# Sums of squares in four 32-column groups, and three blocks on the first half's rows

## The diff under test

- The squares of the input rows are kept in `m[:, k]`, one slot for each row, instead of four slots in `t1`.
- Sums of four rows go to four groups of 32 output columns of the array (`four_sums`), with `ones[:, 0:32]`; two such groups of four make a half. Each of the four stripes of 32 partitions of PSUM then holds the sum of two rows. ScalarE copies them to `t1` (`sums_copied`), and one full fp32 matmul against ones adds them up (`joined`); the root's scale is divided by 32.
- In the first half three blocks take the rows, the third from its fifth row on beside the two others, and its first four rows in one go before; the sums and the join stand between the products. In the second half the third block's rows are spread among those of the others.
- VectorE's order: the low weights of the fourth block come before the reciprocal of the post norm's second half, and the reciprocal of the first half of the input norm comes behind all rows of the second half.
- In the MLP's first blocks the second tile is evicted directly behind the first, ahead of the first's low part. The fifth block's `begin` waits for two evictions in place of three (there only).

```diff
@@ -275,6 +270,10 @@
 
             return (G[0][:, 0:BANK], G[0][:, BANK:], G[1][:, 0:BANK], G[1][:, BANK:], ST[:, 0:BANK], ST[:, BANK:],
                     PO[:], PV[:])[n]
+
+        def squared_row(k, cols, half):
+
+            return m[:, k, tokens(cols, half, cols[0])]
 
         def chunks(ap):
             return ap.rearrange("p (c t) -> p c t", t=CH)
@@ -525,15 +524,24 @@
 
             def stat_root(s, cols, half=None):
 
-                if s % 2 == 0:
-                    act.wait_ge(sq_used, sq_base(s) + KT * ((half or 0) + 1))
+                if s == 0:
+                    act.wait_ge(sq_used, KT)
+                elif s % 2 == 0:
+                    act.wait_ge(sum_joined, s - 2 + half + 1)
                 else:
                     act.wait_ge(post_sum, s + (half or 0))
                 if s >= 1:
                     act.wait_ge(rstd_ready, stat_count(s - 1, 1 if s == 9 else half))
                 pieces = part(cols, half)
-                nc.scalar.activation(rms[:, tokens(cols, half)], ST[:, pieces[0][2]:pieces[-1][3]], ACT.Sqrt, scale=1.0 / D,
-                                     bias=eps_t[:, 0:1]).then_inc(rms_ready, 1)
+                nc.scalar.activation(rms[:, tokens(cols, half)], ST[:, pieces[0][2]:pieces[-1][3]], ACT.Sqrt,
+                                     scale=1.0 / D if s == 0 or s % 2 else 1.0 / (32 * D), bias=eps_t[:, 0:1])\
+                    .then_inc(rms_ready, 1)
+
+            def sums_copied(s, cols, half):
+
+                act.wait_ge(sq_used, sq_base(s) + KT * (half + 1))
+                (_, _, p0, p1), = part(cols, half)
+                nc.scalar.activation(t1[:, half, 0:p1 - p0], ST[:, p0:p1], ACT.Copy).then_inc(sums_out, 1)
 
             def post_squares(b0, i, cols, layer, n):
 
@@ -572,11 +580,8 @@
 
                 def input_square(k, half):
 
-                    c = tokens(cols, half)
-                    if k + KT * half >= 4:
-                        act.wait_ge(sq_used, sq_base(s) + KT * half + k - 3)
-                    r, o = square_slot(k, half)
-                    nc.scalar.activation(t1[:, r, o:o + c.stop - c.start], hres[:, k, c], ACT.Square).then_inc(sq_ready, 1)
+                    nc.scalar.activation(squared_row(k, cols, half), hres[:, k, tokens(cols, half)], ACT.Square)\
+                        .then_inc(sq_ready, 1)
 
                 for j in range(HELD, KT):
                     half_square_of(j, 0)
@@ -599,9 +604,13 @@
                 stat_root(s - 1, cols, 1)
                 for k in range(7, KT + 2):
                     input_row(k, 0)
-                stat_root(s, cols, 0)
                 for k in range(KT + 2):
                     input_row(k, 1)
+                    if k == 1:
+                        sums_copied(s, cols, 0)
+                    if k == 3:
+                        stat_root(s, cols, 0)
+                sums_copied(s, cols, 1)
                 stat_root(s, cols, 1)
 
             def mlp(layer, cols, i, pre):
@@ -966,14 +975,14 @@
                 add_square(i, 6, cols, 1)
                 low_w(new + 2)
                 input_rows((6, 7), 0)
-                stat_recip(s, cols, 1)
                 low_x(i + 1, *pre, KT - 1, cols, 0)
                 low_w(new + 3)
-                stat_recip(s + 1, cols, 0)
+                stat_recip(s, cols, 1)
                 dve.wait_ge(rstd_ready, stat_count(s, 1))
                 scaled(0, 1)
                 input_rows(range(KT), 1)
                 low_x(i + 1, *pre, KT - 1, cols, 1)
+                stat_recip(s + 1, cols, 0)
                 stat_recip(s + 1, cols, 1)
                 dve.wait_ge(rstd_ready, stat_count(s + 1, 1))
 
@@ -1000,7 +1009,7 @@
                                                     tile(ah[f % 2], j, slice(0, w)).bitcast(F32), ALU.subtract)\
                                 .then_inc(a_ready, 1)
 
-                        def up(b, j, s4):
+                        def evict(b, j, s4):
                             dve.wait_ge(block_done, b + 1)
 
                             if n0 or c or not isinstance(j, int) or j >= 2:
@@ -1013,10 +1022,17 @@
                                                                       rstd[:, s % 2, cols[0] + o.start:cols[0] + o.stop],
                                                                       ALU.max, ALU.mult)
                             last.then_inc(tile_out, 1)
+
+                        def up(b, j, s4):
+                            evict(b, j, s4)
                             low(j, s4)
                         if c == 0:
                             for j in range(8):
-                                up(b0 + UP[c] + j, j, (b0 + UP[c] + j) % 4)
+                                if j != 1:
+                                    evict(b0 + UP[c] + j, j, (b0 + UP[c] + j) % 4)
+                                if j == 0:
+                                    evict(b0 + UP[c] + 1, 1, (b0 + UP[c] + 1) % 4)
+                                low(j, (b0 + UP[c] + j) % 4)
                         else:
                             blocks(dve, b0 + UP[c], 8, up)
                     if 1 <= c < FF_CHUNKS:
@@ -1378,20 +1394,31 @@
 
         @block.tensor
         def _(pe):
-            def stat_tile(s, k, cols, half=None):
-
-                if k == 0 and s >= 1:
-                    pe.wait_ge(rms_ready, stat_count(s - 1, half))
-                pe.wait_ge(sq_ready, sq_base(s) + KT * (half or 0) + k + 1)
-                for t0, t1_, p0, p1 in part(cols, half):
-                    if s == 0:
-                        squares = sq[:, k % 2, t0:t1_]
-                    else:
-                        r, o = square_slot(k, half)
-                        squares = t1[:, r, o:o + t1_ - t0]
-                    last = nc.tensor.matmul(ST[:, p0:p1], ones, squares, start=k == 0, stop=k == KT - 1,
+            def first_sum(k):
+
+                pe.wait_ge(sq_ready, k + 1)
+                for t0, t1_, p0, p1 in part(ALL):
+                    last = nc.tensor.matmul(ST[:, p0:p1], ones, sq[:, k % 2, t0:t1_], start=k == 0, stop=k == KT - 1,
                                             skip_group_check=True)
                 last.then_inc(sq_used, 1)
+
+            def four_sums(s, g, cols, half):
+
+                if g == 0:
+                    pe.wait_ge(rms_ready, stat_count(s - 1, half))
+                (_, _, p0, p1), = part(cols, half)
+                pe.wait_ge(sq_ready, sq_base(s) + KT * half + 4 * g + 4)
+                for r in range(4):
+                    k = 4 * g + r
+                    last = nc.tensor.matmul(ST[32 * r:32 * r + 32, p0:p1], ones[:, 0:32], squared_row(k, cols, half),
+                                            start=g == 0, stop=g == 1, skip_group_check=True)
+                last.then_inc(sq_used, 4)
+
+            def joined(s, cols, half):
+
+                (_, _, p0, p1), = part(cols, half)
+                pe.wait_ge(sums_out, s - 2 + half + 1)
+                nc.tensor.matmul(ST[:, p0:p1], ones, t1[:, half, 0:p1 - p0], start=True, stop=True).then_inc(sum_joined, 1)
 
             def post_stat(s, cols, half=None):
 
@@ -1419,11 +1446,11 @@
                             last_of[0] = nc.tensor.matmul(to[:, p0:p1], wt[:, w, ws], xt[:, k, t0 - off:t1_ - off],
                                                           start=k == 0 and q == 0, stop=k == KT - 1 and q == 2)
 
-            def begin(b):
+            def begin(b, fifth=False):
 
                 pe.wait_ge(lo_ready, b + 1)
                 if not isinstance(b, int) or b >= 2:
-                    pe.wait_ge(tile_out, b - 1)
+                    pe.wait_ge(tile_out, b - (2 if fifth else 1))
 
             def first_blocks(i, b0, hi, lo, cols):
 
@@ -1438,30 +1465,55 @@
                 def start(j):
                     pe.wait_ge(lo_ready, b0 + j + 1)
                     pe.wait_ge(tile_out, b0 + j - 3)
-                for half in range(2):
-                    if half == 0:
-                        start(0)
-                        start(1)
-                    for k in range(KT):
-                        pe.wait_ge(x_ready, x_base(i + 1) + KT * half + k + 1)
-                        if k >= 2:
-                            stat_tile(s, k - 2, cols, half)
-                        for j in range(2):
-                            rows(j, [k], half)
-                            if half and k == KT - 1:
-                                last_of[0].then_inc(block_done, 1)
-                        if k == 4 and half == 0:
-                            post_stat(s - 1, cols, 1)
-                    stat_tile(s, KT - 2, cols, half)
-                    stat_tile(s, KT - 1, cols, half)
-                    for j in range(2, HELD):
-                        if half == 0:
-                            start(j)
-                        else:
-                            pe.wait_ge(rms_ready, stat_count(s, j - 2))
-                        rows(j, range(KT), half)
-                        if half:
```

(58 more changed lines are left out.)

## The computation

```python
def _rmsnorm(x, g):
    xf = x.astype(jnp.float32)
    y = xf * lax.rsqrt(jnp.mean(xf * xf, axis=-1, keepdims=True) + RMS_EPS)
    return (y * g.astype(jnp.float32)).astype(x.dtype)
...
        hres = hres + _rmsnorm(m, norm_g[i, 1])
        h = _rmsnorm(hres, norm_g[i, 2])
        hres = hres + _rmsnorm(_sqrelu_mlp(h, w_up[i], w_down[i]), norm_g[i, 3])
```

## Baseline

| | |
|---|---|
| median of 3 runs | 1647.27 us (1646.14 to 1649.56) |
| profiled execution | 1647.33 us, its span 1645.5 us |
| mean granted clock of TensorE | 0.988 |
| TensorE matmul busy | 1566.9 us (95%) |
| VectorE busy | 785.6 us (48%) |
| ScalarE busy | 620.9 us (38%) |
| GpSimd busy | 530.4 us (32%) |
| sums of squares of input rows at the four junctions (line 1392) | 128 records, 378 ns median |

### Profiler output for the unedited kernel

One profiled execution on the slowest core, in us unless ns is written; L12 is line 12 of the kernel. 1 busy time (PEld: TensorE's weight loads), 2 busy tenths in 40 slices (PEclk: granted clock), 3 DMA queues, 4 the chain that ended last, 5 costly groups with the idle time before them and its releaser, 6 DMA issues.

```text
span 1645.5 us, 31409 instructions
## 1 busy us (share of the span) xinstructions
PE 1566.9 (95%) x12656; PEld 1404.8 (85%) x12656; DVE 785.6 (48%) x1368; ACT 620.9 (38%) x1135; POOL 530.4 (32%) x235
## 2 busy tenths in 40 slices
PE   7999998999999999999999999999999989999895
PEld 6898988999999999999989888888889867777764
DVE  4444443744232231565446642332316799566655
ACT  5566664443232232432224532322324534433321
POOL 3222222044444444134430344444441244450010
PEclk9999999999999999999999999999999999999998
DMA  5121121222222322222222222323222222200001
GB/s 183 53 65 52 53 65 52 65 90 90 90 91 93 99 92 90 78 77 90 91 88 78 77 90 93 100 90 100 92 92 76 64 81 87 90 16 3 3 27 51
DMA packets 35401, 125.66 MB, mean 76 GB/s; under 512 B 3920, under 2 KB 4048, under 8 KB 35280
## 3 DMA queue, kind: packets, MB, share of 16 engines
q1 hardware_dynamic: 35280, 123.90, 23.5%
HBM read 121.79 MB, written 2.10 MB: 75 GB/s over the span
## 4 chain that ended last, share of the span: by engine, by line
PE 70%; DVE 11%; issue 2%; ACT 2%; DVEq 0%; ACTq 0%
PE G L1419 59%; PE G L1689 3%; PE ST L1689 2%; PE ST L1392 2%; PE PV L1689 1%; PE PO L1689 1%; DVE rstd L867 1%; DVE acc L1323 1%; DVE wlo L906 1%; DVE t L1173 0%; DVE z L1176 0%; DVE m L926 0%; ACT rms L535 0%; DVE z L1165 0%; PE PO L1419 0%
## 5 line engine op out<-in xcount | busy, mean ns | idle before, releaser
L462 POOL TENSOR_TENSOR wlo<-raw,whi 128x1024 fp32r<-128x1024 f32 x209 | 507.1, 2427 | 1073.7 <-ACT whi L511 632.9
L1419 PE MATMUL G<-xh,whi 128*128 128x258 f32 (+3 forms) x1504 | 372.0, 310 | 11.7 <-DVE t L1012 6.9
L1419 PE MATMUL G<-xl,whi 128*128 128x258 f32 (+3 forms) x1504 | 358.6, 301 | 0.0
L1419 PE MATMUL G<-xh,wlo 128*128 128x258 f32 (+3 forms) x1504 | 356.8, 300 | 0.0
L1419 PE MATMUL G<-ah,whi 128*128 128x256 f32 (+2 forms) x1024 | 278.5, 313 | 4.7 <-DVE al L1148 2.9
L1419 PE MATMUL G<-al,whi 128*128 128x256 f32 (+2 forms) x1024 | 276.9, 311 | 0.0
L1419 PE MATMUL G<-ah,wlo 128*128 128x256 f32 (+2 forms) x1024 | 276.9, 311 | 0.0
L521 ACT ACTIVATE whi<-raw 128x1024 fp32r<-128x1024 f32 x112 | 118.7, 1060 | 418.8 <-PE G L1419 414.7
L1419 PEld LDWEIGHTS G<-xh,whi 128*128 128x128 f32 x1504 | 244.4, 189 | 30.5 <-issue 11.5
L1419 PEld LDWEIGHTS G<-xh,wlo 128*128 128x128 f32 x1504 | 244.9, 189 | 9.7
L1419 PEld LDWEIGHTS G<-xl,whi 128*128 128x128 f32 x1504 | 243.8, 189 | 10.7
(11 more groups left out here) (306 smaller groups left out, 2021.0 us busy)
## 6 DMA issues: line engine op xcount, KB each, us to landing
raw<-weights_dram SPq DMA_DIRECT2D x225, 512.0 KB, 3.5
hres<-xT_dram SPq DMA_DIRECT2D x8, 264.0 KB, 6.2
out_dram<-hres SPq DMA_DIRECT2D x8, 256.0 KB, 2.1
con<-consts_dram SPq DMA_DIRECT2D x1, 512.0 KB, 7.4
mat<-mats_dram SPq DMA_DIRECT2D x1, 512.0 KB, 8.2
con<-consts_dram SPq DMA_DIRECT2D x1, 392.0 KB, 5.7
vec<-vecs_dram SPq DMA_DIRECT2D x1, 203.0 KB, 2.5
```

The costliest lines, as they stand in the source:

```text
L462: nc.gpsimd.tensor_tensor(wlo[:, s], raw[:, s % 2], whi[:, s].bitcast(F32), ALU.subtract)\
L1419: last_of[0] = nc.tensor.matmul(to[:, p0:p1], wt[:, w, ws], xt[:, k, t0 - off:t1_ - off], start=k == 0 and q == 0, stop=k == KT - 1 and q ...
```

## A guess before measuring

The prediction took TensorE to bound the kernel at four junctions between products. Two MLP junctions at 5 us and two others at 1 us sum to 12 us: 1635.5 us, range 1627 to 1642 us.

## Measured

Run time stayed within half a per cent, down by 0.15%.

| | before | after |
|---|---|---|
| median | 1647.52 us (16 runs, 1646.14 to 1650.46) | 1645.05 us (16 runs, 1642.15 to 1649.20) |
| ratio to before, 95% interval | | 0.9985 [0.9978, 0.9992] |
| profiled execution, its span | 1647.33 us, 1645.5 us | 1642.15 us, 1640.4 us |
| mean granted clock of the profiled execution | 0.988 | 0.988 |
| TensorE matmul busy | 1566.9 us | 1555.0 us |

The change makes the kernel 0.15% faster: some 2.5 us, between 1.3 and 3.6 us by the interval. The profiled execution of after is the shortest of its 16 runs, so the two traces lie 5.1 us apart, twice the measured gain. Single runs of after follow their mean granted clock: 1642.15 us at 0.988, 1649.20 us at 0.982.

What follows compares the result with a forecast made beforehand.

Steps and rivals of the forecast that it cites:

- The cost of the sums: At each of four junctions, four groups of narrow sums and two joins: 2.6 to 5.2 us replace 6.9 us.
- The step that failed first: At the two junctions without an MLP, only the earlier last reciprocal counts: about 1 us each.
- The second step that failed: At each MLP junction, 3.52 us wait nearly goes, 1.7 to 4.3 us of sums go, low-weight waits return: some 5 us.
- The way to a slower kernel: Narrow sums run one after another, joins on top, reciprocal 1 to 3 us later per junction: 1651 us; slower 0.04.

Runs made afterwards that it cites:

- join earlier: Whole change, but second half's second group of four sums and join come earlier, three third-block rows behind the join; 1641.01 us, ratio 0.9947 to the kernel before.

## Looking back

### Why the prediction was wrong

The forecast was 1635.5 us, in a range of 1627 to 1642 us: 12 us less than before. Measured were 1645.05 us against 1647.52 us for the kernel before, 2.5 us less. The direction was right, the size wrong.

The main cause: most of the time saved on TensorE became waiting, because what ends the waits did not come earlier. A junction is the place where one product's output is normed and the next product's first blocks begin; there are four, two of them ahead of an MLP. The narrow sums and the new row order, without the earlier release of the fifth block, take 10.4 us of work from TensorE, and the kernel then is 3.8 us slower than before (ratio 1.0023 [1.0008, 1.0038]). At the two MLP junctions it reaches the seventh block 0.15 us earlier and 0.13 us later than before. The release alone, without one narrow sum, makes the kernel 6.3 us faster (0.9962 [0.9949, 0.9975]). The two effects add up to the 2.5 us measured.

**The cost of the sums: right.** Four narrow sums side by side were taken as 0.43 to 1.07 us a group. A group delays the products by 0.76 us, where four full sums one after another delay them by 1.72 us: 2.3 times as fast. A junction's sums are now four groups and two joins of 0.43 us, 3.9 us instead of 6.9, within the forecast's 2.6 to 5.2. That is 3.0 us saved at each of four junctions, and TensorE's busy time fell by 11.9 us. The Trainium skill, "TensorE: Matmul & The Clock Gate", section "Why this matters for your kernels", gives 2.38 times for three tiles of 32 output columns at 512 columns of data; this trace has 2.3 times for four tiles, fp32 and 256 columns. The 0.33 us that a group costs above one full sum lie around its borders and in its 0.57 us: 0.21 us pass from the last wide product to the first narrow sum (318.25 to 318.46), where products are 0.12 apart. The Trainium skill, "TensorEngine Tiling (Array Packing)", section "Key Properties", says that changing the tiling mode drains the engine; the wider step agrees, and no run here isolates it.

**The step that failed first: that fewer sums bring the last reciprocal earlier**, by about 1 us at each junction. It stands 36.5 to 36.6 us after the junction's first reciprocal with the change and stood 36.5 to 36.8 us after it before, so it came 0.04 to 0.15 us earlier. The new row order puts seven of the third block's eight rows of the second half ahead of the join: 21 products at 0.12 us, 2.5 us. The first half has a new wait of 0.8 us for the third block's low weights and has lost one of 0.4 us. Together that eats the 3.0 us saved on sums nearly to nothing. With three of those rows moved behind the join the reciprocal came 1.1 us earlier at all four junctions, and the kernel took 1641.01 us. The forecast gave its 1 us without a sum for what else stands ahead of the instruction that all wait for. At the two junctions without an MLP this was all the forecast counted on: what follows the junction's last wait starts 0.2 us earlier instead of 1.

**The second step that failed: that the wait of 3.52 us ahead of the fifth block nearly goes and only waits for low weights come back**, for 5 us at each MLP junction. The fifth block did start 5.25 us earlier into the first of these junctions, and the waits for low weights that the forecast took as about 1 us each came to 0.81 and 0.41 us. But the fifth block is released by two evictions, and the sixth needs four. The fourth tile's eviction ends 12.0 us after the start of the last reciprocal (336.14 to 348.14), behind a chain that the change leaves alone: ScalarE's squares stand behind the next weights' high part, VectorE's low part behind the squares, the next eviction behind the low part. So 2.63 and 3.2 us of waiting came back ahead of the sixth block. With the squares ahead of the weights the waits were 0.15 and 0.20 us, and the kernel took 1638.29 us. The end of the sixth block came 2.3 us earlier into the first MLP junction and 1.6 us earlier into the second, not 5.

**The clock was left out of the sum.** In these traces it goes to half (1.2 instead of 2.4 GHz) beside waits, and time is lost on the matmuls that run before it is back. At the convolution's junction TensorE waited 2.7 us before the change and the clock stayed full; with it the wait was 3.6 us and the clock fell. In windows of before (start:end us, length, busy us of TensorE, its weight loads, VectorE, ScalarE and GpSimd, granted clock, DMA share, GB/s):

```profile
731.00:733.00 2.00, 1.51 (x12) 1.51 (x13) 1.03 (x3) 0.53 (x1) 1.93 (x1) 1.00 0.33 127
733.00:735.00 2.00, 2.00 (x19) 2.00 (x18) 0.00 (x0) 0.53 (x1) 1.79 (x2) 1.00 0.17 33
```

and of after:

```profile
729.00:731.00 2.00, 1.18 (x10) 1.19 (x11) 1.36 (x4) 0.56 (x2) 1.60 (x1) 1.00 0.41 164
731.00:733.00 2.00, 2.00 (x12) 2.00 (x11) 0.00 (x0) 0.75 (x1) 1.88 (x2) 0.50 0.10 12
```

There are 12 matmul records in 2 us at half clock and 19 at full clock. The stretch of 912 records that follows takes 110.47 us instead of 108.96 in the chain of waits: 1.5 us lost for the same products. In these two traces it comes back: a fall behind a wait of 2.93 us at 848.25 us of before did not come behind the same wait of after, and the next stretch of the chain is 1.5 us shorter. Of before:

```profile
848.25 31.81 PE G L1419 x180
```

and of after:

```profile
848.09 30.26 PE G L1446 x180
```

Both traces have a mean clock of 0.988, so the 5.1 us between them are not put down to the clock. On the medians it bears. The change's runs had a mean granted clock of 0.982 to 0.988, most of them 0.985 to 0.987, and those of before 0.986 to 0.989; the profiled run of the change had 0.988, the highest of its runs. At a mean clock of 0.987 three runs of the change took 1643.21 to 1644.32 us and four of before 1647.91 to 1648.87 us, some 4.5 us apart instead of 2.5. So about 2 us of the missing gain go with the lower clock; this is an estimate from few runs. With the sums and rows alone, waits of 5.5 and 5.9 us stood ahead of the fifth blocks, and the clock of its runs went down to 0.979 and their time up to 1656.81 us.

**The way to a slower kernel** that was named, narrow sums running one after another, did not come. The loss that did come was one by waiting and clock, with every sum fast.

What stays open: the narrow sums in the old row order, without the third block's rows ahead of the join, were not run, so what they would earn by themselves is not measured. By the reciprocal's answer to three rows (1.1 us) they should bring it earlier; that is argued, not shown. VectorE's new order of reciprocals and low weights was not run apart from the sums either, nor was the release apart from the new order of the first two evictions.

### What to carry to other kernels

Before costing work saved on the busiest engine, find the one instruction whose result ends the next wait (here the last reciprocal), and count only what stands ahead of it in that engine's order; filler moved in front of it spends the saving again. When a wait on n buffers is loosened, look at once at the next block's wait, and ask what paces the release of the buffers it needs. And don't expect a gain from shortening TensorE's work against a fixed release time: the idle stretch grows, and the kernel can end slower with less work, as here with 10.4 us less work and mean clocks down to 0.979.

### What the runs showed of the hardware

- The length of a wait did not by itself say whether the clock falls. It fell beside waits of 1.97 us (release alone, second MLP junction) and 2.63 us (whole change, first). It stayed full with 1.37 us (release alone, first), with 2.74 us (before, the convolution's junction) and with 3.19 us (join earlier, second MLP junction). Beside one wait of 2.93 us it fell before the change and not after. The runs of one kernel differ with their mean clock: the whole change took 1642.15 us at 0.988 and 1649.20 us at 0.982.
- VectorE's subtraction of 128x514 took 0.70 us while GpSimd was idle. It took 1.97 us when 1.41 us of it lay beside GpSimd's 2.40 us subtraction of weights (342.07 against 341.08 to 343.48 in the change's trace), and 1.37 us when 0.83 us did (346.10 against 344.56 to 346.93). In both the rest is some 0.55 us. The chain that paces the fourth tile's eviction runs through it.
- Eight fp32 records in four 32-column groups delayed the products by 0.76 us: 0.57 us from the first of them to the next product, and wider steps before and behind. One full fp32 sum of two records delayed them by 0.43 us, four by 1.72 us.
